# Convolving channels by tokens in the recurrence of a hybrid decoder step

**Profile.** One profiled execution on the slowest core, in us unless ns is written; L12 is line 12 of the kernel. 1 busy time (PEld: TensorE's weight loads), 2 busy tenths in 40 slices (PEclk: granted clock), 3 DMA queues, 4 the chain that ended last, 5 costly groups with the idle time before them and its releaser, 6 DMA issues. The chain is left out here.

```text
span 2172.3 us, 22903 instructions
## 1 busy us (share of the span) xinstructions
PE 1638.8 (75%) x8689; PEld 832.3 (38%) x8689; DVE 1313.5 (60%) x1937; ACT 407.9 (19%) x1049; POOL 717.6 (33%) x573
## 2 busy tenths in 40 slices
PE   3699977988999754776667156888885399999980
PEld 2343333333333202665556134445553133333330
DVE  3999989888889835777775453666654211111117
ACT  2200000000000022334333002323331011111111
POOL 1245556445456534433333000000000244444413
PEclk8799965999999856767878557999996599999995
DMA  8688999999999994113210425101000799999857
GB/s 298 216 280 338 421 419 416 420 420 420 418 423 422 418 413 175 69 70 132 73 69 16 152 88 205 49 25 46 28 25 20 314 351 393 401 423 395 326 169 271
DMA packets 121762, 544.46 MB, mean 251 GB/s; under 512 B 27775, under 2 KB 34239, under 8 KB 77726
## 3 DMA queue, kind: packets, MB, share of 16 engines
q0 software_dynamic: 63824, 416.06, 47.6%
q1 hardware_dynamic: 57574, 126.88, 16.3%
q10 hardware_dynamic: 256, 0.07, 0.0%
HBM read 575.66 MB, written 52.15 MB: 289 GB/s over the span
## 5 line engine op out<-in xcount | busy, mean ns | idle before, releaser
L551 PE MATMUL ps<-ram 128*128 128x512 f32 (+1 forms) x1152 | 487.0, 576 | 0.0
L466 DVE TENSOR_TENSOR ram<-ram 128x2048 f32<-128x2048 f32 x128 | 293.0, 2290 | 71.9 <-DMA ram<-in_cache_k,pd_pages 67.9
L551 PEld LDWEIGHTS ps<-ram 128*128 128x128 f32 x1152 | 220.6, 208 | 280.1 <-issue 280.1
L473 DVE TENSOR_REDUCE ram<-ram 128x32 f32<-128x2048 f32 x128 | 291.5, 2278 | 0.0
L328 POOL DMA_INDIRECT ram<-in_cache_k,pd_pages x128 | 170.2, 1330 | 297.0 <-DVE ram L473 274.5
L563 PE MATMUL ps<-ram 128*32 128x512 f32 x1024 | 167.7, 748 | 113.0 <-DMA ram<-in_cache_v,pd_pages 101.7
L335 POOL DMA_INDIRECT ram<-in_cache_v,pd_pages x128 | 211.8, 1655 | 118.7 <-PE ps L563 63.5
L1640 POOL DMA_DIRECT2D scr_hn<-am_hn x9 | 6.1, 676 | 479.4 <-DVE am_hn L1771 479.4
L2244 PE MATMUL ps<-arena,ex_xT 128*64 128x512 f32 x704 | 155.9, 596 | 0.0
L388 ACT ACTIVATE ram<-ps 128x512 f32<-128x512 f32 (+1 forms) x72 | 39.2, 544 | 545.3 <-PE ps L551 545.3
L2216 DVE COPY ex_hhT<-ps 128x256 f32<-128x256 f32 x32 | 13.6, 424 | 204.0 <-PE ps L2259 204.0
(11 more groups left out here) (396 smaller groups left out, 2472.1 us busy)
## 6 DMA issues: line engine op xcount, KB each, us to landing
ram<-scr_proj SPq DMA_DIRECT2D x36, 768.0 KB, 7.9
scr_ys<-ex_y SPq DMA_DIRECT2D x64, 256.0 KB, 7.4
scr_proj<-ram SPq DMA_DIRECT2D x63, 256.0 KB, 7.3
ram<-in_w_in SPq DMA_DIRECT2D x7, 2048.0 KB, 30.1
ram<-in_x SPq DMA_DIRECT2D x9, 512.0 KB, 4.6
x<-scr_proj SPq DMA_DIRECT2D x1, 4608.0 KB, 14.9
am_x<-in_x SPq DMA_DIRECT2D x9, 512.0 KB, 3.3
scr_hn<-am_hn POOLq DMA_DIRECT2D x9, 512.0 KB, 3.1
```

The lines of the kernel that those rows point to most:

```text
L466: v.tensor_tensor(keys[:, j % RING], keys[:, j % RING], bc(q[:, b:b + 1, :], P, CHUNK, HW), ALU.mult).then_inc(k_mult, 1)
L473: v.tensor_reduce(s[:, b % 2, CHUNK * i:CHUNK * (i + 1), :], keys[:, j % RING].rearrange("p a (c j) -> p a c j", j=DQ), AX_X, ALU.add).the ...
L551: last = pe.matmul(ps[:, 4 + u % 4, 0:wd], xT[:, t, c * P:(c + 1) * P], w_in[:, n % NW, c, 0:wd], start=(c == 0), stop=(c == KD - 1))
```

**Timings so far.**

| what | value |
|---|---|
| time, median of 3 runs | 2172.59 us (2172.53 to 2180.37) |
| time of the profiled execution | 2174.14 us |
| span of the profiled execution | 2172.3 us |
| PE busy | 1638.8 us (75%) |
| DVE busy | 1313.5 us (60%) |
| ACT busy | 407.9 us (19%) |
| POOL busy | 717.6 us (33%) |

**Reference program.**

```python
c, z, a, b, dq, dk, dv = split_proj(rmsnorm(xp, w_norm_mix[l]) @ w_in[l])
...
ext = jnp.concatenate([conv_prev, xc], axis=1)            # conv_prev: three rows of zeros
conv = jax.nn.silu(sum(ext[:, i:i + t] * w_conv[i] for i in range(CONV_W)))   # CONV_W = 4
q, k, v = jnp.split(conv, [GDN_QK_W, 2 * GDN_QK_W], axis=-1)
q = l2norm(q...) * (GDN_DK ** -0.5)
k = l2norm(k...)
o, s_new = gdn_chunked(pad(q), pad(k), pad(v), pad(g), pad(beta), s0)
```

**Patch.** The projection of the 1536 convolution columns for the first eight tiles is done with the weight block as the stationary operand and 512 tokens as the moving one, so that it yields channels by tokens, stored to a new scratch array `projT`; the ninth tile is projected as before and also transposed on PE. A tile of the convolution is loaded with one transfer of 128 + 3 tokens per channel, into one of two buffers; the taps are a column per channel (an input transposed on the host) instead of a row broadcast to 128 partitions. For q and k, ACT makes the first tap and DVE adds three taps in blocks of 128 x 128; PE transposes the sums back to tokens by channels in PSUM. For v, PE multiplies by diagonal matrices of the taps, four accumulated products per block. Tanh and `silu` run in three parts of 512 columns, out of PSUM, for tile t+2 at the end of turn t. The q, k, v parts share one PSUM bank. The normalisation's steps are split between two levels, and tile 0's convolution stands beside the last value products of the first stage.

```diff
@@ decode_pe / unit
+                if t in TURNED:
+                    m, g = t[1:]
+                    last = pe.matmul(ps[:, 4 + u % 4, :], w_in[:, n % NW, c, m * P:(m + 1) * P], xT[:, g * SPAN:(g + 1) * SPAN, c * P:(c + 1) * P], start=(c == 0), stop=(c == KD - 1))
...
+            if j >= STEPS:
+                beside_last(j - STEPS)
@@ gdn_sp
-        sp.dma_start(w_conv[:].rearrange("p i c -> p (i c)"), A["w_conv"].rearrange("i c -> (i c)").partition_broadcast(P)).then_inc(w_loaded, 16)
+        sp.dma_start(w_conv[:], A["w_conv_t"]).then_inc(w_loaded, 16)
...
-                sp.wait_ge(qkv_ready, t)
-            for i in range(CONV_W):
-                sp.dma_start(cs[:, i, :], A["proj"][t * P + i:(t + 1) * P + i, 0:CONV_CH]).then_inc(cs_loaded, 16)
+            if t >= 2:
+                sp.wait_ge(conv_ps, 3 * (t - 1))
+            t0 = t * P - EDGE if t else 0
+            sp.dma_start(cs[:, t % 2, :, EDGE + t0 - t * P:EDGE + P], A["projT"][:, t0:(t + 1) * P].rearrange("(b p) t -> p b t", p=P)).then_inc(cs_loaded[t % 2], 16)
@@ gdn_act
+        def first_tap(t, g):
...
+            for b in range(g * HB, (g + 1) * HB):
+                last = act.activation(cv[:, b, :], cs[:, t % 2, b, 0:P], ACT.Copy, scale=w_conv[:, b, 0:1])
+            last.then_inc(tap_ready, 1)
+
+        def tanh_conv(t, g):
+            act.wait_ge(conv_ps, 3 * t + g + 1)
+            act.activation(th[:, g * HW:(g + 1) * HW], ps[:, CV_PS, :], ACT.Tanh, scale=0.5).then_inc(th_ready, 1)
...
+            if conv:
+                tanh_conv(t + 2, 1)
+                square_qk(t + 2)
+                tanh_conv(t + 2, 2)
@@ gdn_dve
-            ch.done(v.tensor_tensor(cs[:, 0, :], cs[:, 0, :], w_conv[:, 0, :], ALU.mult))
...
-            v.tensor_tensor(cs[:, 0, :], cs[:, 0, :], cs[:, 2, :], ALU.add).then_inc(conv_ready, 1)
+        def tap(t, g, i):
...
+            for b in range(g * HB, (g + 1) * HB):
+                last = v.scalar_tensor_tensor(cv[:, b, :], cs[:, t % 2, b, i:i + P], w_conv[:, b, i:i + 1], cv[:, b, :], ALU.mult, ALU.add)
...
+        def silu(t, g):
+            dve.wait_ge(th_ready, 3 * t + g + 1)
...
+            v.scalar_tensor_tensor(qkv[:, t % 2, g, :], th[:, g * HW:(g + 1) * HW], 1.0, ps[:, CV_PS, :], ALU.add, ALU.mult).then_inc(qkv_ready, 1)
@@ gdn_dve, the turn
             if n >= 6:
                 merged(t, 6)
+            if conv:
+                silu(t + 2, 1)
+            if out:
+                out_scaled(t - 1)
+            if conv:
+                silu(t + 2, 2)
@@ gdn_pe
+    def turn_conv(pe, t, g):
...
+        if t or g:
+            pe.wait_ge(qkv_ready, 3 * t + g)
...
+        for h in range(H):
+            if g < 2:
+                last = pe.transpose(bank(CV_PS)[:, h, :], cv[:, g * HB + h, :], ident[:])
+                continue
+            for i in range(CONV_W):
+                last = pe.matmul(bank(CV_PS)[:, h, :], cs[:, t % 2, g * HB + h, i:i + P], diag[:, h, i, :], start=(i == 0), stop=(i == CONV_W - 1))
+        last.then_inc(conv_ps, 1)
...
             if n >= 6:
                 merge(t, 6)
+            if conv:
+                turn_conv(pe, t + 2, 2)
```

More of the change, by code:

```diff
@@ L99, with rsqrt_guess @@
 RSQRT_STEPS = 12
-def rsqrt(nc, ch, y, x, tmp, scale, bias, times=1.0):
+def rsqrt_guess(nc, ch, y, x, tmp, scale, bias):
     v = nc.vector
@@ L108, in rsqrt, with rsqrt_steps @@
     ch.link(v.tensor_scalar(y.bitcast(I32), tmp.bitcast(I32), -1, 0x5F3759DF, ALU.mult, ALU.add))
-    for step in range(3):
+def rsqrt_steps(nc, ch, y, x, tmp, steps, times=1.0):
+    v = nc.vector
+    for step in steps:
         last = times if step == 2 else 1.0
@@ L113, in rsqrt @@
         ch.link(v.scalar_tensor_tensor(y, tmp, 1.5 * last, y, ALU.add, ALU.mult))
+def rsqrt(nc, ch, y, x, tmp, scale, bias, times=1.0):
+    rsqrt_guess(nc, ch, y, x, tmp, scale, bias)
+    rsqrt_steps(nc, ch, y, x, tmp, range(3), times)
 def bc(ap, *shape):
@@ L124 @@
 LAST = TILES - 1
-UNITS = [(0, LAST), (1, LAST)] + [(n, t) for n in range(2) for t in range(LAST)] + [(n, t) for n in range(2, len(COLS)) for t in (LAST, *range(LAST))]
+CONV_COLS = (4, 5, 6)
+BLOCKS = 512 // P
+SPAN = 512 // P
+TURNED = [("across", m, g) for m in range(BLOCKS) for g in range(LAST // SPAN)]
+UNITS = [(0, LAST), (1, LAST)] + [(n, t) for n in range(2) for t in range(LAST)] + \
+        [(n, t) for n in range(2, len(COLS)) for t in ((LAST, *TURNED[0:2], ("turned",), *TURNED[2:]) if n in CONV_COLS else (LAST, *range(LAST)))]
 TILE_ORDER = (LAST, *range(LAST))
@@ L169 @@
     kn_used: object
-    zeroed: object
     pv_done: object
@@ L223, in project_and_decode @@
     x_loaded = [sem("x_loaded0"), sem("x_loaded1")]
-    cleared, zeroed = sem("cleared"), kept("zeroed")
     sq_ready, steps = sem("sq_ready"), sem("dve_steps")
@@ L256, in store @@
             sp.wait_ge(evac, u + 1)
-            sp.dma_start(A["proj"][t * P + CONV_W - 1:(t + 1) * P + CONV_W - 1, c:c + wd], out[:, u % NO, 0:wd]).then_inc(stored[u % NO], 16)
+            if t == ("turned",):
+                dst, src = A["projT"][c:c + wd, LAST * P:RPAD].rearrange("(m p) t -> p m t", p=P), out[:, u % NO, :].rearrange("p (m t) -> p m t", m=BLOCKS)
+            elif t in TURNED:
+                ch0, t0 = c + t[1] * P, t[2] * SPAN * P
+                dst, src = A["projT"][ch0:ch0 + P, t0:t0 + SPAN * P], out[:, u % NO, :]
+            else:
+                dst, src = A["proj"][t * P + CONV_W - 1:(t + 1) * P + CONV_W - 1, c:c + wd], out[:, u % NO, 0:wd]
+            sp.dma_start(dst, src).then_inc(stored[u % NO], 16)
         load_x(0)
@@ L316, in decode_sp @@
         for i in range(NO):
-            sp.wait_ge(stored[i], 16 * (NU // NO))
+            sp.wait_ge(stored[i], 16 * len(range(i, NU, NO)))
         sp.wait_ge(out_done, 32)
     def decode_pool(pool):
-        pool.memset(zero[:], 0.0).then_inc(cleared, 1)
-        pool.wait_ge(cleared, 1)
-        pool.dma_start(A["proj"][0:CONV_W - 1, :].rearrange("i n -> (i n)").rearrange("(p n) -> p n", p=24), zero[:]).then_inc(zeroed, 16)
         def keys_of(j):
@@ L530, in decode_dve, with decode_pe @@
                 weights(b - 1)
-    def decode_pe(pe):
+    def decode_pe(pe, beside_last):
         def turn(k):
@@ L549, in unit @@
                 pe.wait_ge(evac, u - 3)
-            for c in range(KD):
-                last = pe.matmul(ps[:, 4 + u % 4, 0:wd], xT[:, t, c * P:(c + 1) * P], w_in[:, n % NW, c, 0:wd], start=(c == 0), stop=(c == KD - 1))
+            if t == ("turned",):
+                u0 = UNITS.index((n, LAST))
+                assert u - u0 < NO
+                pe.wait_ge(evac, u0 + 1)
+                for m in range(BLOCKS):
+                    last = pe.transpose(ps[:, 4 + u % 4, m * P:(m + 1) * P], out[:, u0 % NO, m * P:(m + 1) * P], ident[:])
+                last.then_inc(mm_done, 1)
+                return
+            for c in range(KD):
+                if t in TURNED:
+                    m, g = t[1:]
+                    last = pe.matmul(ps[:, 4 + u % 4, :], w_in[:, n % NW, c, m * P:(m + 1) * P], xT[:, g * SPAN:(g + 1) * SPAN, c * P:(c + 1) * P], start=(c == 0), stop=(c == KD - 1))
+                else:
+                    last = pe.matmul(ps[:, 4 + u % 4, 0:wd], xT[:, t, c * P:(c + 1) * P], w_in[:, n % NW, c, 0:wd], start=(c == 0), stop=(c == KD - 1))
             last.then_inc(mm_done, 1)
@@ L584, in decode_pe @@
                 weigh(j - V_LAG)
-    done = Decoded(mm_done, evac, k_used, w_ready, kn_used, zeroed, pv_done, o_copied, o_stored, sample_out)
+            if j >= STEPS:
+                beside_last(j - STEPS)
+    done = Decoded(mm_done, evac, k_used, w_ready, kn_used, pv_done, o_copied, o_stored, sample_out)
     return done, decode_sp, decode_pool, decode_act, decode_dve, decode_pe
@@ L591 @@
 HALVES = (slice(0, HP_), slice(HP_, P))
+FIRST_TURNS = (12, 14, 16)
 LEVELS = [6] * LAST + [max(1, (LP - LAST * P - 1).bit_length() - 1)]
@@ L611, in recurrence @@
     pairs_t, ident_c = levels[:, 6, :], levels[:, 7, :]
-    w_conv = at("w_conv", [P, CONV_W, CONV_CH])
+    NB = CONV_CH // P
+    EDGE = CONV_W - 1
+    w_conv = at("w_conv", [P, NB, CONV_W])
     w_gn = at("w_gn", [P, DV])
@@ L619, in recurrence @@
     gu, bu = at("gu", [P, TILES, H]), at("bu", [P, TILES, H])
-    cs, th = at("cs", [P, CONV_W, CONV_CH]), at("th", [P, CONV_CH])
+    diag = at("diag", [P, NB // 3, CONV_W, P])
+    cs, cv, th = at("cs", [P, 2, NB, EDGE + P]), at("cv", [P, NB, P]), at("th", [P, CONV_CH])
     qkv = at("qkv", [P, 2, 3, HW])
@@ L639, in recurrence @@
     g_loaded, w_loaded, c_loaded, od_loaded, od_ready = sem("g_loaded"), sem("w_loaded"), sem("c_loaded"), sem("od_loaded"), sem("od_ready")
-    cs_loaded, z_loaded = sem("cs_loaded"), sem("z_loaded")
+    cs_loaded, z_loaded = [sem("cs_loaded0"), sem("cs_loaded1")], sem("z_loaded")
     gate_a, gate_b, gate_c = sem("gate_exp"), sem("gate_log"), sem("gates_ready")
     dsteps, asteps, psteps = sem("dve_steps"), sem("act_steps"), sem("pool_steps")
```

(168 more changed lines are left out.)

9 lines of the change are left out of this document (2 added, 7 removed).

**Effect.** Faster: a run takes 0.65% less time than it did.

The changed kernel takes 2158.98 us (median of 5 runs, 2152.9 to 2163.64) against 2172.59 us (median of 5 runs, 2168.77 to 2180.37). The ratio is 0.9935, with a 95% interval of 0.9912 to 0.9958: 0.65% faster, some 14 us where 47 were forecast.

A forecast was written before the change was run, and what follows sets the result against it. DVE was taken to pace the recurrence and transfers the first stage; 2172.6 us less 40 us (net 5 us a turn, eight turns) and 7 us of unloaded taps gave about 2125 us, range 2085 to 2155.

The forecast's parts named there:

- 40 us saved over eight turns of the recurrence: Recurrence: a net 5 us a turn over eight turns, 40 us.
- 7 us in the first stage: First stage, bound by transfers at 419 GB/s: the broadcast taps, 3.1 MB, are no longer loaded, saving 7 us.
- DVE sets the pace of a turn: Recurrence, 42.2 us a turn: PE idles 40.7 us in four turns ahead of level products, nearly all for DVE's merges.
- 24 tap blocks at 0.22 us each, 7.4 us a tile with the three `silu` parts: DVE's convolution: from about 17.5 us a tile to 7.4 us, so DVE loses 10 us a turn.
- The load wait of 2.4 us a turn goes: Convolution's first multiply on DVE: its load wait, 9.5 us per four tiles, disappears, 2.4 us a turn.
- v's products, with the tanh and `silu` behind them, cost about 7 us at the end of the turn: PE at turn's end, ahead of the next level 1: 16 products at 4.3 us; with tanh and silu about 7 us little hidden.
- So the turn: Each turn of the recurrence: DVE and load-wait savings less PE's added work leave a net saving of 5 us.
- The way to slower, PE at its lower clock and a stall of the last value products: PE sets pace: doubled v products and tile 0 stall cost 14 us a turn against 12.4 saved; about 2190 us, chance 0.07.

**Why the prediction was wrong.**

The prediction was 2125 us, from 40 us saved over eight turns of the recurrence and 7 us in the first stage. Measured were 2159 us. The main cause: the q and k taps were split into 24 DVE instructions of 128 x 128 a tile, and about nine of these a turn waited for a POOL product each, so DVE was nearly as long on the convolution as before, 17.2 us a tile against 17.5, and the turn stayed at 38.9 us. With the four blocks of a tap in one instruction (all with the first block's taps) the same elements brought the turn to 34.3 us and the time to 2131.6 (the kernel before took 2166.5 beside it); with POOL's products cut in halves, and DVE's instructions left as they were, the turn fell to 36.6 us and the time to 2142.4 (2172.7 for the kernel before).

- **DVE sets the pace of a turn: right.** Before, PE waited 65.1 us in the eight turns for DVE's full merges; after, still 37.8 us.
- **24 tap blocks at 0.22 us each, 7.4 us a tile with the three `silu` parts: this is the step that failed.** The estimate came from a block of the same shape in the state update (0.34 us), which reads one input from PSUM and does not wait for POOL: 28 of its 36 instructions stand beside POOL's work in the kernel before, and all take 0.34 to 0.35 us. A tap block reads both inputs from SBUF, and a wait for POOL was no term of the sum. By itself the price was a little low: 0.285 us a block with POOL idle, 6.8 us for 24 where 5.3 were put. In the turn 24 blocks take 15.2 us, and the other 8.4 us are waits: 67 of the run's 216 blocks took over 0.5 us, and each of these ended 0.15 us behind the end of a POOL product. The old passes of 128 x 1536 had paid the same toll, but once per 1.75 us: they took 2.8 us where a POOL product was under way as they began. That was in the rows of the kernel before, as the unexplained gap between passes of one shape at 1.75 and at 2.82 us. DVE's busy time in the eight turns fell by 5.4 us and not by 80.
- **The load wait of 2.4 us a turn goes: right, and worth more.** With one load per tile and one row of taps in the kernel before, and DVE's passes kept, a turn fell by 3.2 us.
- **v's products, with the tanh and `silu` behind them, cost about 7 us at the end of the turn: right in place; of the size only a part was measured.** The sixteen products took 5.7 us a turn, not 4.3. With four transposes in their place, 5.1 us less of PE's work, a turn fell by 3.2 us, and DVE's wait for the last tanh from 6.0 to 2.5 us a turn. The tanh and the `silu` stayed in that run.
- **So the turn.** The load wait and v's products, 3.2 us each way, are of the size to cancel, and the taps saved DVE almost nothing: 38.9 us stayed 38.9. What the transposes of q and k and the split normalisation add or save was not measured apart.
- **7 us in the first stage: right in kind, half the size.** Only the broadcast taps (3.1 MB) were counted. The shifted rows of the first tiles stand in the same stretch, and the two together are 5.9 MB less (37.13 to 31.21 MB). The last value product starts 13.8 us earlier, the turns 12.8 us earlier; the kernel before with about the same bytes gone got there 12.7 us earlier. In the four kernels made from the changed one it started 9.3 to 11.9 us earlier than before, so the figure is good to some us. That is where the measured gain came from.
- **The way to slower, PE at its lower clock and a stall of the last value products, did not come.** PE's granted clock in the eight turns rose, from 0.73 to 0.82, and the value products ended earlier.

The profiled executions differ by 21.5 us, the medians by 13.6; the first stage and the eight turns make 13.2 us of the 21.5. The 5.9 us that the last stretch of the recurrence shows between the profiles went with a higher granted clock of PE (0.80 to 0.87, below); whether the change raised it is not shown.

**What to carry to other kernels.**

Before a pass on DVE is split into small instructions, look at what POOL does at that moment: where both inputs lay in SBUF, the wait here was per instruction, up to one POOL product each, and not per element (8.59 us for eight blocks beside seven POOL products, 2.19 us for the same elements in two instructions). Fewer and wider DVE instructions and shorter POOL instructions shortened the turn; taps placed where POOL rests were not tried. The wide form as it was run leaves taps out, since one instruction takes one column of taps; cutting POOL's products in halves left nothing out, and took the kernel to 2142.4 us. When one shape has two prices in a trace, find out why before estimating with the cheaper one. Where a stage is bound by transfers, count all the bytes that stand in it, those for the next stage too.

**What the runs showed of the hardware.**

DVE and POOL took turns, whole instruction by whole instruction: all 67 long tap blocks of the changed kernel ended 0.15 us behind the end of a POOL product. With both inputs in SBUF a DVE instruction waited even when it was tiny: the subtraction over 128 x 4 took 0.15 us with POOL idle and 0.95 us beside a POOL product. It goes both ways: POOL's first product of a turn had a median of 1.04 us in the changed kernel and 1.54 us where DVE's taps were 0.75 us passes of 128 x 512. DVE instructions with one input in PSUM did not wait: the merge took 0.67 us and four state updates 1.12 us while POOL was at work on its halves, though the state update also reads a column of one value per partition from SBUF. The Trainium skill, page "SBUF — State Buffer", sections "Who interferes with whom" and "SBUF: two separate sides", says the same: a DVE instruction with two SBUF inputs contends with a GpSimd instruction that reads SBUF, the lock is exclusive and lasts the whole instruction, and one with at most one SBUF input does not contend outside the two-port modes. The traces agree in each of these points, with the numbers above.

The stretch of the recurrence behind the eight turns holds the same 506 or 507 products in every kernel and took 60.1, 59.1 and 59.6 us at a granted clock of 0.80, 54.7 us at 0.84, and 54.2, 53.7 and 55.3 us at 0.87 or 0.88. These means mix moments at 1.2 and at 2.4 GHz. The kernel before and the changed one were at the two ends; the changed kernel with one DVE instruction per tap was at the slow end with the kernel before. What sets the level there was not tested.
